# Gate exponentials of two heads moved among the query copies, with later first coefficients and a wait of its own for each early V row

## The edit

The exponentials of heads 0 and 1 move from behind ScalarE's 16 query copies to ahead of copies 8 and 13. VectorE makes the gates of these heads after dot 20 instead of dot 12. The coefficients and diagonals of groups 0 to 4 come after groups 5, 6, 6, 7 and 7 (3, 4, 5, 6, 7 before); later groups stay three behind. GpSimd waited for query product 8 ahead of V row 0 and for all 16 ahead of V row 8; now V row i waits for query product i + 1 alone, for i below 16. The order of the gathers is unchanged.

```diff
--- before.py
+++ after.py
@@ -1030,7 +1030,10 @@
     U_RING = 10
     V_RING = TOPK
     V_BEHIND = 16
+    V_STEP = [i + V_BEHIND for i in range(SEL)]
     COEF_BEHIND = 3
+    COEFS_AFTER = {5: (0,), 6: (1, 2), 7: (3, 4), **{g: (g - COEF_BEHIND,) for g in range(8, GROUPS)}}
+    EXP_BEFORE = {8: 0, 13: 1}
     LATE_ROWS = range(SEL - U_RING + 2, SEL)
 
 
@@ -1182,10 +1185,10 @@
                 if j >= U_RING:
                     pool.wait_ge(dotted, j - U_RING + 1)
                 gather(u_row(j), d["expert_u"][:, :], expert[:, j:j + 1], u_loaded[j % U_RING])
-            i = j - V_BEHIND
-            if i in (0, PEER_HEADS):
-                pool.wait_ge(q_ready, PEER_HEADS + i)
-            if i >= 0 and i in WHOLE:
+            i = V_STEP.index(j) if j in V_STEP else SEL
+            if i in WHOLE:
+                if i < V_RING:
+                    pool.wait_ge(q_ready, i + 1)
                 if i >= V_RING:
                     pool.wait_ge(summed, i - V_RING + 1)
                 gather(v_row(i), v_table, expert[:, i:i + 1], v_loaded[i % V_RING])
@@ -1228,8 +1231,15 @@
             squares(FFN, n, h, halves[n])
             if n == 0:
                 take_turned(1)
+        def gate_exp(i):
+            act.wait_ge(best_ready, i + 1)
+            act.activation(gate_e[:, i, :], best[:, i, :], ACT.Exp, bias=neg_best[:, i:i + 1],
+                           accum_out=gate_sum[:, i:i + 1]).then_inc(gate_e_ready, 1)
+
         roots(FFN)
         for i in range(2 * PEER_HEADS):
+            if i in EXP_BEFORE:
+                gate_exp(EXP_BEFORE[i])
             act.wait_ge(q_ready, i + 1)
             if i >= 2:
                 act.wait_ge(s_ready, i - 1)
@@ -1239,11 +1249,6 @@
                 act.wait_ge(s_ready, j + 1)
                 act.mul(scores[:, j // 2, j % 2, :], s_out[j % 2], rstd[:, FFN, 0:1]).then_inc(scores_ready, 1)
 
-        def gate_exp(i):
-            act.wait_ge(best_ready, i + 1)
-            act.activation(gate_e[:, i, :], best[:, i, :], ACT.Exp, bias=neg_best[:, i:i + 1],
-                           accum_out=gate_sum[:, i:i + 1]).then_inc(gate_e_ready, 1)
-
         def activate(g):
             at = slice(g * GROUP, (g + 1) * GROUP)
             act.wait_ge(dotted, (g + 1) * GROUP)
@@ -1264,14 +1269,12 @@
             act.wait_ge(dotted, LATE_ROWS[k] + 1)
             act.mul(w["gate_hi"][:, k, :], w["gate"][:, k, :], w["row_gains"][:, 2, k:k + 1]).then_inc(gate_hi_ready, 1)
 
-        for i in range(2):
-            gate_exp(i)
         for g in range(GROUPS):
             activate(g)
             if g % PER_HEAD == 1 and 1 < g // PER_HEAD + 1 < PEER_HEADS and g > PER_HEAD:
                 gate_exp(g // PER_HEAD + 1)
-            if g >= COEF_BEHIND:
-                diagonals(g - COEF_BEHIND)
+            for ready in COEFS_AFTER.get(g, ()):
+                diagonals(ready)
             if g == COEF_BEHIND:
                 act.wait_ge(ple_out, 1)
                 act.copy(ple[:], joined(wide[:])).then_inc(ple_ready, 1)
@@ -1443,13 +1446,14 @@
                 choose_second(i + 1)
                 if i + 1 == PEER_HEADS - 1:
                     half_experts()
-            if j == COEF_BEHIND * GROUP:
+            if j == 5 * GROUP:
                 gates(0)
                 gates(1)
             if k == 3 * GROUP - 1 and 0 < i < PEER_HEADS - 1:
                 gates(i + 1)
-            if k % GROUP == GROUP - 1 and g >= COEF_BEHIND:
-                coefs(g - COEF_BEHIND)
+            if k % GROUP == GROUP - 1:
+                for ready in COEFS_AFTER.get(g, ()):
+                    coefs(ready)
             if SEL - j <= 3:
                 gate_weights_lo(j - SEL + 3)
         for g in range(GROUPS - COEF_BEHIND, GROUPS):
```

## The program it belongs to

```python
def peer(xn, w_query, sub_keys, expert_u, expert_v):       # 8 heads, top 16 of 128 x 128 experts
    q = (xt @ w_query).reshape(T, PEER_HEADS, 2, PEER_HALF)
    scores = jnp.einsum('thcd,ckd->thck', q, sub_keys)
    top_s, top_i = lax.top_k(scores, K)
    ...
    best_s, best_pos = lax.top_k(cand_s, K)
    expert_idx = jnp.take_along_axis(cand_i, best_pos, axis=-1)
    gates = jax.nn.softmax(best_s, axis=-1)
    ...
        u = jnp.take(expert_u, ic, axis=0)
        vv = jnp.take(expert_v, ic, axis=0)
        act = jax.nn.gelu(jnp.einsum('cd,chkd->chk', xc, u), approximate=False)
        coef = (gc * act).astype(xc.dtype)
        return jnp.einsum('chk,chkd->cd', coef, vv)
```

## Baseline

| | us |
|---|---|
| median of 3 runs | 658.14 |
| lowest, highest | 657.53, 662.15 |
| profiled execution, device time | 654.0 |
| its span, slowest core (core 3) | 651.9 |
| spans of the 8 cores | 641.9 to 651.9 |
| core 3: TensorE, VectorE, ScalarE, GpSimd busy | 489.8, 363.5, 178.2, 303.0 |
| core 3: bytes moved by DMA, mean rate | 172.73 MB, 265 GB/s |

### Profiler output for the unedited kernel

How to read it: one execution, slowest core, us unless ns; L and a number is a source line. 1 busy time by engine, 2 the same in 40 slices (tenths; PEclk the granted TensorE clock), 3 DMA queues, 4 the chain that set the end, 5 groups by cost and what they waited for, 6 DMA issues and landing times.

```text
span 651.9 us, 5957 instructions; the slowest of 8 cores (641.9 to 651.9 us)
## 1 busy us (share of the span) xinstructions
PE 489.8 (75%) x1898; PEld 295.9 (45%) x1898; DVE 363.5 (56%) x827; ACT 178.2 (27%) x387; POOL 303.0 (46%) x283
## 2 busy tenths in 40 slices
PE   6998999999996547791958765385667476666894
PEld 4997888777866545340323221132222132222363
DVE  4555557676438742964747545454745553333883
ACT  5655244153421103230112130031121030012614
POOL 0000451000006471777666688378588478666430
PEclk8999999999999688797778899989899977888998
DMA  8978110199877985999999999999999999999840
GB/s 235 316 226 253 57 46 6 30 287 303 275 238 236 324 268 189 285 334 324 330 335 324 340 333 322 343 324 325 332 324 314 331 325 323 327 323 328 294 141 32
DMA packets 49470, 172.73 MB, mean 265 GB/s; under 512 B 6008, under 2 KB 7304, under 8 KB 49440
## 3 DMA queue, kind: packets, MB, share of 16 engines
q0 software_dynamic: 37008, 134.23, 62.8%
q1 hardware_dynamic: 12288, 37.93, 19.1%
q10 hardware_dynamic: 144, 0.20, 0.1%
HBM read 171.74 MB, written 0.52 MB: 264 GB/s over the span
## 4 chain that ended last, share of the span: by engine, by line
PE 31%; DMA 20%; issue 14%; POOL 11%; DVE 5%; another core or an unknown queue 5%; ACT 1%; ACTq 0%; DVEq 0%
PE y L1567 8%; DMA u_rows<-in_expert_u,expert 8%; DMA w_out_then_query<-in_expert_v,expert 6%; POOL u_rows L1173 5%; DMA u_rows_high<-in_expert_u,expert 4%; POOL w_out_then_query L1173 3%; PE y L1530 2%; POOL w_query L1173 2%; PE small L955 2%; PE wide L1530 2%; DMA w_out_then_query<-in_expert_v,expert_half 2%; POOL u_rows_high L1173 1%; DVE product L1432 1%; PE wide L102 1%
## 5 line engine op out<-in xcount | busy, mean ns | idle before, releaser
L1173 POOL DMA_INDIRECT u_rows<-in_expert_u,expert x104 | 113.3, 1090 | 154.8 <-DVE expert L1343 84.7
L1432 DVE SCALAR_TENSOR_TENSOR product<-u_rows,xn 128x1024 bf16<-128x1024 f32 x104 | 126.1, 1229 | 103.0 <-issue 64.0
L1567 PE MATMUL y<-w_query,diag 128*128 128x512 f32 x244 | 132.7, 692 | 67.2 <-issue 33.8
L1567 PE MATMUL y<-w_out_then_query,diag 128*128 128x512 f32 x236 | 119.3, 634 | 53.9 <-issue 24.6
L1567 PEld LDWEIGHTS y<-w_query,diag 128*128 128x128 f32 x244 | 50.1, 217 | 148.6 <-issue 118.0
L1567 PEld LDWEIGHTS y<-w_out_then_query,diag 128*128 128x128 f32 x236 | 43.2, 199 | 129.6 <-issue 122.7
L1173 POOL DMA_INDIRECT w_query<-in_expert_v,expert x63 | 68.3, 1084 | 21.4 <-issue 16.7
L1173 POOL DMA_INDIRECT w_out_then_query<-in_expert_v,expert x56 | 56.4, 1007 | 22.4 <-issue 13.8
L1250 ACT ACTIVATE gelu<-dot 128x4 f32<-128x4 f32 x32 | 6.3, 203 | 209.4 <-DVE product L1432 141.1
L1258 ACT ACTIVATE diag<-ident,coef 128x128 f32<-128x128 f32 x122 | 40.0, 389 | 79.9 <-remote 39.1
L1432 DVE SCALAR_TENSOR_TENSOR product<-u_rows_high,xn 128x1024 bf16<-128x1024 f32 x24 | 29.2, 1232 | 24.1 <-DMA u_rows_high<-in_expert_u,expert 14.1
(11 more groups left out here) (299 smaller groups left out, 896.4 us busy)
## 6 DMA issues: line engine op xcount, KB each, us to landing
mix_xt<-in_x_t SPq DMA_DIRECT2D x8, 512.0 KB, 7.4
piece_raw<-in_w_q SPq DMA_DIRECT2D x8, 512.0 KB, 10.8
w_out_then_query<-in_w_out SPq DMA_DIRECT2D x1, 4096.0 KB, 16.5
w_query<-in_w_query SPq DMA_DIRECT2D x2, 2048.0 KB, 29.4
w_gate<-in_w_ple_gate SPq DMA_DIRECT2D x1, 4096.0 KB, 16.2
w_out_then_query<-in_w_query SPq DMA_DIRECT2D x8, 512.0 KB, 6.4
mix_x<-in_x SPq DMA_DIRECT2D x7, 512.0 KB, 8.2
piece_raw<-in_w_v SPq DMA_DIRECT2D x8, 388.0 KB, 7.3
```

The source lines that it names most:

```text
L1173: pool.indirect_dma_start(out=rows, out_offset=None, in_=table, in_offset=bass.IndirectOffsetOnAxis(ap=index, axis=0)).then_inc(arrived, 16)
L1432: dve.scalar_tensor_tensor(out=product[:, j % 2, :], in0=u_row(j), scalar=1.0, in1=xn[:], op0=ALU.mult, op1=ALU.mult, accum_out=dot[:, j:j ...
L1567: return pe.matmul(y[:, n, :], diag[:, BY_TENSOR.index(j) % DIAGS, :], v_row(j)[:, halves[n]], start=(j == rows[0]), stop=(j == rows[-1]))
```

## Measured

Change in run time: -0.70%.

| | before | after |
|---|---|---|
| median of 20 runs each, us | 659.76 | 655.77 |
| lowest, highest | 657.44, 666.03 | 653.71, 665.88 |
| profiled execution, device time | 654.0 | 654.14 |
| spans of the 8 cores in it | 641.9 to 651.9 | 646.8 to 652.0 |

The ratio to the kernel before is 0.9930, 95% interval 0.9907 to 0.9953: about 4.6 us faster, of 659.8 (the medians of all runs differ by 4.0 us). The two profiled executions took the same time, and that of the kernel before lies 3.4 us under the lowest of its 20 runs. So they show where work moved, and the runs show what that was worth.

What follows compares the result with a forecast made beforehand. The long gather stretch is bound by transfers (DMA share 0.99); bringing cores 1 and 3 down to core 6 gives 4.6 us, a bit more if core 6 gains, so 658.1 becomes 653.0 us, range 648.0 to 658.0.

Steps and rivals of the forecast that it cites:

- VectorE stops ahead of the thirteenth dot for the two gate sums, and after the change does its dots instead of waiting.: Core 3: VectorE waits 21.6 us for gate sums made after the last query copy; the change lets it do dots.
- The hole on core 3 is worth 7.4 us, and not all of it arrives.: Transfers at 250 to 262 us: 126 against 328 GB/s is worth 7.4 us; core 0 already used about 3 us.
- Cores 1 and 3 come down to core 6, at 647.3 us.: Slowest cores' spans: 650.1 and 651.9 us fall to core 6's 647.3 us, a gain of 4.6 us.
- the half microsecond that the forecast added for it: Core 6's span: a bit more than the 4.6 us gain if core 6 gains too.
- The V waits cost and give little, as the query products are mostly done by then.: GpSimd's individual waits ahead of V rows: little cost or gain, query products being mostly done; no size given.
- ScalarE may come so late that VectorE waits at dot 23, for 665 us.: Late copies and GELUs hold VectorE at dot 23; 8 us beyond the slack gives about 665 us; slower by over 1%: 0.07.
- TensorE has slack for its later sums.: TensorE starts its sums later but has sixteen V slots of slack.

Runs made afterwards that it cites:

- the first four runs: Exponentials early alone, gates and coefficients late alone, V waits alone, all but the V waits, each against the kernel before: 0.9925, 0.9951, 0.9983, 0.9946.
- the last two runs: The unedited changed kernel against the kernel before, ratio 0.990; and the changed kernel with VectorE stopped at dot 8, 660.8 us against 654.3 us.

## Looking back

### Why the prediction was right

The forecast was 653.0 us from 658.1, a gain of about 5 us; measured were 655.8 us from 659.8, a ratio of 0.993 (0.9907 to 0.9953), 4.6 us.

The main cause. In the kernel before, two of the eight cores stopped fetching for some microseconds while the others did not, and those two set the time. VectorE stood behind its 13th dot product (dot 12, counted from 0) for exponentials that ScalarE made only after its last query copy (21.6 us on core 3); GpSimd, held by the ring of ten U rows, stopped issuing; between 250 and 262 us core 3 moved 126 GB/s and core 1 29. After the change they moved 326 and 321, because VectorE got five dots further before it stood. Three tests bear this out. With the exponentials moved and nothing else, core 3 moved 294 GB/s there and core 1 276, and the ratio was 0.9925 (0.988 to 0.997). With the waits of GpSimd for the V rows changed and nothing else, VectorE's stop and the hole stayed (112 and 119 GB/s), and the ratio was 0.9983 (0.9937 to 1.0029). With an added wait that stops VectorE at dot 8 until ScalarE's last copy, the changed kernel rose from 654.3 to 660.8 us, about the level of the kernel before (661.3). The third test stops VectorE earlier than the kernel before did, and on more cores, so it shows that such a stop costs microseconds and not that the old one cost just these.

Point by point:

- *VectorE stops ahead of the thirteenth dot for the two gate sums, and after the change does its dots instead of waiting.* Right about the place that matters, half right about what becomes of it. The stop stands behind that dot and not ahead of it. The wait for the exponentials went, but on core 3 VectorE did only dots 13 to 17 and then stood again, from about 240 to 262 us with short work in between, for things that the trace does not name. It stood about 22 us in both kernels. What the change bought is the five dots: they free five U rows, and with the V rows between them GpSimd issued ten more gathers, the last one on core 3 at 253.1 us instead of 244.3 and on core 1 at 251.6 instead of 239.4. Ten gathers of 0.5 MB are an estimated 16 us of transfers at 328 GB/s. Moving the exponentials alone gave 0.9925 (0.988 to 0.997), and moving the gates and coefficients alone gave 0.9951 (0.9916 to 0.9987). Either lets VectorE get further before it stands, so one would expect them to overlap; the whole change gave 0.9930 and, on another chip, 0.990 (0.9844 to 0.9956), which does not show a sum but cannot shut one out.
- *The hole on core 3 is worth 7.4 us, and not all of it arrives.* Right in kind. Core 3 ended 4.7 us earlier in the profiled execution, and core 1, whose hole comes to 12 us x (328 - 29) / 328 = 10.9 us by the same sum, 3.3 us. With the transfers of core 1 dry (2 GB/s from 252 to 260 us), core 0 ran at 413 GB/s, and it had 314 between 250 and 262 us when the hole was filled. Part of the hole also came back later: from 262 to 280 us core 1 moved 258 GB/s, after 306 before. On the chip where cores 5 and 7 were the slow two, their median spans fell from 658.5 and 654.4 us to 651.2 and 649.5, two others rose from 641.1 and 638.8 to 645.0 and 645.2, and the mean of all eight stayed (645.2, 645.4). The change mostly evens out the cores; it makes the chip as a whole hardly faster. Memory shared by a pair explains only part of this: cores 0 to 3 of that chip, with no slow core among them, also took 1.0 to 4.8 us longer, and no run shows why.
- *Cores 1 and 3 come down to core 6, at 647.3 us.* The size fitted, the picture less. In the profiled execution after, cores 1 and 3 stood at 646.8 and 647.2 us, but now cores 0, 2 and 5, 642.2, 644.0 and 642.5 us before, were last at 651.4, 651.5 and 652.0. Core 6 did not gain (647.9 us), so the half microsecond that the forecast added for it has no support; that the sum came out near the measured gain is in part luck. The two single executions took 654.0 and 654.1 us; the gain shows in the medians only.
- *The V waits cost and give little, as the query products are mostly done by then.* The reason was wrong. On the two slow cores the last query copy came at 266 to 269 us, later than the 253 us of before, and with the old wait put back GpSimd stood ahead of V row 8 for 14.1 and 11.9 us, at 186 and 146 GB/s between 250 and 262 us. With later gates alone, under the old waits, it stood there for 10.1 and 8.9 us, at 206 and 274 GB/s. Once VectorE gets further, these waits are the next to hold GpSimd, and with a wait for each slot's own product cores 1 and 3 moved 321 and 326 GB/s. In the time it was small: the V waits alone gave 0.9983 (0.9937 to 1.0029), all but the V waits 0.9946 (0.9905 to 0.9987). Whether they add some tenths of a per cent to the rest stays open, and so does why a kernel with this much of the hole left was as fast as the others.
- *ScalarE may come so late that VectorE waits at dot 23, for 665 us.* The lateness came: ScalarE's longest unnamed wait on core 3 grew from 11.4 to 28.0 us. But VectorE had unnamed waits of its own in that time (8.3 us in all at one line, 6.3 us at another), reached dot 20 only at 264.1 us, and was not held by the first coefficients. GpSimd's longest wait was 9.2 us, with enough rows on their way to keep 326 GB/s from 250 to 262 us and 285 from 262 to 280 us.
- *TensorE has slack for its later sums.* Right in the main: GpSimd waited for a V slot 3.0 us at the longest, on core 1 between 262 and 290 us. On core 0 TensorE did nothing from 250 to 262 us, at a granted clock of 0.50 (1.2 GHz), against 8.86 us busy before, and the DMA share of core 3 between 280 and 610 us is 0.99 as before.

That both the mean of the cores and the rate of the long stretch (328 GB/s on core 3 before, 320 after) speak of shared memory is an inference from these numbers; no run here idled a neighbour on purpose.

### What to carry to other kernels

Where a stretch is bound by transfers at a share of 0.99, look on every core for the places ahead of it where the share falls, and follow them back over the ring to the engine that frees its slots: a wait of about 22 us on VectorE cost here because GpSimd could run only ten rows ahead. Price such a hole on the cores that set the time, and take off what the neighbour already made of it. When several parts of a change lengthen the same slack, expect them to overlap. When the first wait is gone, look at which comes up next: here the engine stood as long as before, and it was the five dots done ahead of it that counted.

### What the runs showed of the hardware

- ScalarE stood still ahead of query copies whose products were done, on core 3 for 11.4 us at the longest in the kernel before and for 28.0 us in the changed one. Transfers were full meanwhile: in the changed kernel the DMA share of core 3 was 0.99 to 1.00 from 235 to 262 us, and in the kernel before another wait, of 11.3 us, ended at 243.2 us, in this stretch with a share of 0.99:

```profile
235.00:250.00 15.00, 4.87 (x22) 4.29 (x23) 0.00 (x0) 1.33 (x5) 8.07 (x9) 0.77 0.99 305
```

- That wait goes with GpSimd's issuing. On the two slow cores of seven profiled executions (before, after, the four kernels with a part of the change, and the changed kernel on the second chip), the last long one ended 4.6 to 8.1 us after GpSimd had issued its last gather ahead of its own stop, in 13 of the 14 cases. In the changed kernel that gather was issued at 253.1 us on core 3, and the copy came at 259.5 us. The 14th case is core 3 of the kernel before, where the wait ended 1.1 us ahead of that gather. With VectorE stopped at dot 8, GpSimd stopped at 235.7 instead of 258.9 us on core 7 and the last copy came at 245.9 instead of 272.4 us. What joins the two stays open.
- The long waits fell on two cores of a chip: 1 and 3 in the profiles of before and after and in the first four runs, 5 and 7 in the last two runs; core 0 had 6.0 us at most in the kernel before. The profile's page of either kernel has two queues of the kind "instruction" (15 packets each). The Trainium skill, Runtime: NRT & Kernel Launch, Instruction fetch mechanics, says that each engine's sequencer fetches its code in blocks over a DMA queue of its own, and calls the cost mostly hidden. If that is what these waits are, here it was not hidden; the trace names no releaser, so the cause stays open.
- Two single profiled executions, of 654.0 and 654.1 us, would have shown no gain; twenty runs of each show 0.7%. With eight cores whose spans move by several microseconds from run to run, the slowest of them is a noisy number.
